# A hybrid retention and attention block on 8 cores: own tiles reordered, four filler banks in the retention, first x^T copy and own loads moved

### Which function is being tuned?

```python
def _bidir_retention(q, k, v, log_decay):
    fwd = _retention_dir(q, k, v, log_decay[0], True)
    bwd = _retention_dir(jnp.flip(q, 1), jnp.flip(k, 1), jnp.flip(v, 1), log_decay[1], False)
    return fwd + jnp.flip(bwd, 1)
...
    h = _rmsnorm(x, norm_g)
    proj = jnp.einsum('bsd,de->bse', h, w_in)
    rq, rk, rv, rg, aq, ak, av, ag, mr, ma = _split_columns(proj)
...
    ret = _group_norm(_bidir_retention(rq, rk, rv, ret_log_decay))
    y_r = jnp.einsum('bse,ed->bsd', jax.nn.silu(rg) * ret, w_ret_o)
    att = _window_attention(aq, ak, av, attn_sink)
    y_a = jnp.einsum('bse,ed->bsd', jax.nn.silu(ag) * att, w_attn_o)
    merged = jax.nn.sigmoid(mr) * y_r + jax.nn.sigmoid(ma) * y_a
    return x + jnp.einsum('bsd,de->bse', merged, w_out)
```

### What was edited?

- In the state stage ScalarE copies the first x^T behind two squares rather than six, and then does two squares a tile until it is six ahead again.
- SyncE's loads of the own tiles wait for 32 key products.
- In the own stage VectorE updates the backward state ahead of the next mean square, and multiplies the decay tables of a head one tile later than ScalarE makes their exponentials.
- In the retention the fillers take turns in four banks (0, 1, 6, 7) and the outputs have one pair (4, 5), so the outputs of a tile wait for the group norm of the tile before. The outputs come ahead of the second half of the next forward state product. The first uses of these banks in the next stage wait accordingly.

```diff
@@ -274,17 +274,19 @@
             e.activation(out=E1[:, NOWN:NT, h], in_=ctab[:, 0, NOWN:NT], func=AF.Exp, scale=lgrep[:, h:h + 1])
             e.activation(out=E2[:, NOWN:NT, h], in_=ctab[:, 1, NOWN:NT], func=AF.Exp,
                          scale=lgrep[:, 4 + h:5 + h]).then_inc(a_exp, 1)
-        for s in range(1, LEAD):
-            square(s)
+        square(1)
+        done = 2
         for t in range(NO):
             e.wait_ge(t_tp, t + 1)
             if t >= 3:
                 e.wait_ge(t_k, t - 2)
             e.activation(out=xT[t % 3], in_=tpb[t % 2], func=AF.Copy).then_inc(a_xt, 1)
-            if t + LEAD < NO:
-                square(t + LEAD)
-            elif t + LEAD < NO + 3:
-                own_square(e, t + LEAD - NO)
+            while done < NO + 3 and done <= min(t + LEAD, 2 * t + 2):
+                if done < NO:
+                    square(done)
+                else:
+                    own_square(e, done - NO)
+                done += 1
 
     def dve_state(e):
         e.wait_ge(d_small, 16)
@@ -437,6 +439,7 @@
 
     def sp_own(e):
         e.wait_ge(v_w, 1)
+        e.wait_ge(t_k, 32)
         for q in range(NI):
             if q >= 3:
                 e.wait_ge(v_hn, q - 2)
@@ -524,11 +527,11 @@
                 second_values(q - 1)
             if q + 2 < NI:
                 own_normalise(e, q + 2)
+            update(q - 3)
             if q + 3 < NI:
                 own_mean_square(e, q + 3)
-            update(q - 3)
-            if 6 <= q < 10:
-                h = q - 6
+            if 7 <= q < 11:
+                h = q - 7
                 e.wait_ge(a_td, h + 1)
                 e.tensor_tensor(out=tD[0], in0=tD[0], in1=ctab[:, 6, :], op=ALU.mult)
                 e.tensor_tensor(out=tD[1], in0=tD[1], in1=ctab[:, 7, :], op=ALU.mult).then_inc(v_tm, 1)
@@ -648,7 +651,8 @@
     rs = A(47.75, 16, F32)
     nmr = A(47.8125, 16, F32)
     PS_SC, PS_KV = 2, 3
-    PS_O = [[4, 5], [6, 7]]
+    PS_O = [4, 5]
+    PS_R = [0, 1, 6, 7]
     d_wro = sem("d_wro")
     t_kq, a_kq, t_q, a_q, v_q = sem("t_kq"), sem("a_kq"), sem("t_q"), sem("a_q"), sem("v_q")
     a_pf, p_kf, t_kv, t_sc, v_su, v_at = sem("a_pf"), sem("p_kf"), sem("t_kv"), sem("t_sc"), sem("v_su"), sem("v_at")
@@ -697,7 +701,7 @@
     r_place = {g: u for u, g in enumerate(r_order)}
 
     def r_bank(g):
-        return r_place[g] % 2
+        return PS_R[r_place[g] % 4]
 
     def r_seq(kind, i):
 
@@ -705,10 +709,17 @@
 
     def r_free(e, g):
 
-        if r_place[g] < 2:
+        u = r_place[g]
+        if u < 2:
             e.wait_ge(a_ht, NI)
-            return
-        kind, i = r_order[r_place[g] - 2]
+        elif u < 4:
+            e.wait_ge(v_bsu, LAST)
+        else:
+            r_read(e, r_order[u - 4])
+
+    def r_read(e, g):
+
+        kind, i = g
         if kind == "kt":
             e.wait_ge(a_kq, r_seq(kind, i) + 1)
         elif kind == "z":
@@ -719,6 +730,10 @@
             e.wait_ge(v_rg, i + 1)
         else:
             e.wait_ge(a_ro, i + 1)
+
+    def r_last(e, bank):
+
+        r_read(e, [g for g in r_order if r_bank(g) == bank][-1])
 
     def pe_ret(e):
         def kv(n, half):
@@ -751,12 +766,10 @@
             e.wait_ge(v_q, 2 * (n // 2) + 2)
             if n == 0:
                 e.wait_ge(a_bpb, NOWN)
-            if n == 1:
-                e.wait_ge(v_bsu, LAST)
-            if n >= 2:
-                e.wait_ge(a_tn, n - 1)
+            if n >= 1:
+                e.wait_ge(a_tn, n)
             for h in range(4):
-                bank = banks[PS_O[n % 2][h // 2]][:, 256 * (h % 2):256 * (h % 2 + 1)]
+                bank = banks[PS_O[h // 2]][:, 256 * (h % 2):256 * (h % 2 + 1)]
                 vsl = slice(256 * h, 256 * (h + 1))
                 e.matmul(bank, lhsT=ATb[n % 2][:, h, :], rhs=v_tok[:, n, vsl], start=True, stop=False)
                 e.matmul(bank, lhsT=qfT[n // 2 % 2][:, h, n % 2, :], rhs=Pfb[n % 2][:, vsl], start=False, stop=False)
@@ -778,9 +791,9 @@
                     pe_ret_out(e, g[1], banks[r_bank(g)])
                 else:
                     pe_ret_filler(e, g)
+            outputs(i)
             if i + 1 < NOWN:
                 kv(i + 1, 1)
-            outputs(i)
             for g in FB[i]:
                 if g[0] == "ro":
                     r_free(e, g)
@@ -878,7 +891,7 @@
                 e.wait_ge(t_z, n)
             for h in range(4):
                 o = e.activation(out=tn[:, 256 * h:256 * (h + 1)],
-                                 in_=banks[PS_O[n % 2][h // 2]][:, 256 * (h % 2):256 * (h % 2 + 1)],
+                                 in_=banks[PS_O[h // 2]][:, 256 * (h % 2):256 * (h % 2 + 1)],
                                  func=AF.Identity, scale=rs[:, h:h + 1], bias=nmr[:, h:h + 1])
             o.then_inc(a_tn, 1)
 
@@ -954,7 +967,7 @@
             for h in range(4):
                 e.wait_ge(t_o, 4 * n + (h | 1) + 1)
                 e.bn_stats(out=st[:, h, :],
-                           in_=banks[PS_O[n % 2][h // 2]][:, 256 * (h % 2):256 * (h % 2 + 1)]).then_inc(v_st, 1)
+                           in_=banks[PS_O[h // 2]][:, 256 * (h % 2):256 * (h % 2 + 1)]).then_inc(v_st, 1)
             if n >= 1:
                 e.wait_ge(v_nmr, n)
             for h in range(4):
@@ -1143,7 +1156,7 @@
     def filler_free(e, g):
 
         if place[g] < 2:
-            e.wait_ge(a_tn, NOWN)
+            r_last(e, PS_G[place[g]])
             return
         kind, i = order[place[g] - 2]
         if kind == "q":
@@ -1200,8 +1213,9 @@
                     e.wait_ge(v_su, 2 * LAST)
                 elif s == 2:
                     pe_ret_filler(e, ("z", LAST))
-                    e.wait_ge(a_z, NOWN)
-                    e.wait_ge(a_ro, 24)
+                    r_last(e, 0)
+                elif s == 3:
+                    r_last(e, 1)
                 elif s >= 4:
                     e.wait_ge(v_kn, s - 3)
                 for k in range(8):
@@ -1212,6 +1226,8 @@
                 e.wait_ge(v_kn, x + 1)
                 if x >= 2:
                     e.wait_ge(v_kt, x - 1)
+                else:
+                    e.wait_ge(a_tn, NOWN)
                 for c in range(2):
                     o = e.transpose(out=bank_bf(4 + x % 2)[:, c, :], in_=kn[x % 2][:, 128 * c:128 * (c + 1)],
                                     identity=ident)
```

### Where does the old version spend its time?

The page is one execution under the profiler, slowest core; times in us unless marked ns, Lnnn a source line. Parts: engine busy times, 40 slices in busy tenths (PEclk is TensorE's granted clock), DMA queues, the critical chain, the costliest instruction groups (busy, mean ns, idle before and its releaser), DMA issues.

```text
span 1358.1 us, 23338 instructions; the slowest of 8 cores (1352.5 to 1358.1 us)
## 1 busy us (share of the span) xinstructions
PE 1210.0 (89%) x7548; PEld 612.8 (45%) x7548; DVE 719.3 (53%) x1512; ACT 650.4 (48%) x976; POOL 301.1 (22%) x331
## 2 busy tenths in 40 slices
PE   0999999999999997797678888996988989999998
PEld 0555555555555453345445444442434444444443
DVE  4355555555555743445565453454467656576433
ACT  3855555555555254454445555442565554555300
POOL 2211111111100021112122121423134425343110
PEclk9999999999999998898999999999899999999999
DMA  9984444455550145105000027430030000003156
GB/s 185 156 134 63 63 63 63 63 74 70 74 75 6 47 91 112 47 16 78 2 1 1 1 40 126 68 61 0 1 63 1 1 1 1 1 1 63 62 184 250
DMA packets 37189, 81.88 MB, mean 60 GB/s; under 512 B 3408, under 2 KB 6736, under 8 KB 37072
## 3 DMA queue, kind: packets, MB, share of 16 engines
q0 software_dynamic: 29008, 52.50, 26.2%
q1 hardware_dynamic: 8064, 27.89, 6.1%
HBM read 124.48 MB, written 8.39 MB: 98 GB/s over the span
## 4 chain that ended last, share of the span: by engine, by line
PE 75%; DVE 9%; issue 6%; ACT 6%; DMA 2%; POOL 2%; DVEq 0%; ACTq 0%; POOLq 0%
PE ps_all L417 14%; PE ps_all L406 13%; PE ps_all L1173 4%; PE ps_all L1651 4%; PE ps_all L1361 4%; PE ps_all L593 4%; PE ps_all L1396 4%; PE ps_all L1387 4%; PE ps_all L395 4%; PE ps_all L835 3%; PE ps_all L821 3%; PE ps_all L1378 3%; PE ps_all L1208 2%; PE ps_all L813 2%; DMA arena<-x 2%
## 5 line engine op out<-in xcount | busy, mean ns | idle before, releaser
L417 PE MATMUL ps_all<-arena 128*128 128x512 bf16 x896 | 213.3, 381 | 8.8 <-ACT arena L283 8.8
L406 PE MATMUL ps_all<-arena 128*128 128x512 bf16 x896 | 210.9, 379 | 0.0
L283 ACT ACTIVATE arena<-ps_all 128x1024 bf16<-128x1024 bf16 x112 | 114.7, 1024 | 188.9 <-PE ps_all L395 188.0
L349 DVE TENSOR_TENSOR arena<-ps_all,arena 128x512 bf16<-128x512 f32 x112 | 77.4, 691 | 193.7 <-PE ps_all L417 193.7
L417 PEld LDWEIGHTS ps_all<-arena 128*128 128x128 bf16 x896 | 87.6, 98 | 113.6 <-issue 10.7
L246 POOL DMA_DIRECT2D arena<-x x112 | 59.4, 533 | 335.8 <-ACT arena L264 333.2
L264 ACT ACTIVATE arena<-arena 128x1024 bf16<-128x1024 bf16 x112 | 117.6, 1050 | 9.2 <-DMA arena<-x 9.1
L406 PEld LDWEIGHTS ps_all<-arena 128*128 128x128 bf16 x896 | 83.2, 98 | 80.9 <-issue 0.2
L1419 ACT ACTIVATE arena<-ps_all 128x1024 bf16<-128x1024 f32 x96 | 97.6, 1021 | 28.6 <-PE ps_all L1332 28.4
L593 PE MATMUL ps_all<-arena 128*128 128x512 bf16 x384 | 96.4, 406 | 3.1 <-ACT arena L449 3.1
L395 PE MATMUL ps_all<-arena 128*128 128x128 bf16 x896 | 69.3, 221 | 21.7 <-ACT arena L264 21.7
(11 more groups left out here) (166 smaller groups left out, 1839.2 us busy)
## 6 DMA issues: line engine op xcount, KB each, us to landing
arena<-x POOLq DMA_DIRECT2D x112, 256.0 KB, 9.1
arena<-x SPq DMA_DIRECT2D x34, 512.0 KB, 4.5
arena<-w_in POOLq DMA_DIRECT2D x4, 2048.0 KB, 17.5
out<-arena SPq DMA_DIRECT2D x16, 512.0 KB, 3.5
arena<-w_in POOLq DMA_DIRECT2D x3, 1024.0 KB, 12.7
arena<-w_in POOLq DMA_DIRECT2D x1, 3072.0 KB, 26.2
arena<-w_in POOLq DMA_DIRECT2D x8, 256.0 KB, 10.2
arena<-w_ret_o POOLq DMA_DIRECT2D x1, 2048.0 KB, 19.4
```

The lines of the kernel that those rows point to most:

```text
L283: e.activation(out=xT[t % 3], in_=tpb[t % 2], func=AF.Copy).then_inc(a_xt, 1)
L406: o = e.matmul(banks[PS_J[u % 3]], lhsT=xr[s % RX][:, 128 * b:128 * (b + 1)], rhs=kp[s % RK], start=(j == 0), stop=(j == 7))
L417: o = e.matmul(banks[PS_K[s % 2]], lhsT=xT[s % 3][:, k, :], rhs=w_kg[:, k, :], start=(k == 0), stop=(k == 7))
```

### How fast was the old version?

| what | us |
|---|---|
| median of three runs | 1361.29 |
| the profiled execution: its own time, and its span | 1359.63, 1358.1 |
| TensorE busy, share of the span | 1210.0, 89% |
| first key product (L417) starts at, idle before it, waiting for the copy L283 | 32.58, 8.85 |
| one copy L283, one square L264 in the steady part of the start | 1.02, 1.05 |
| own stage: waits of L605 for VectorE L500 | 21.9 |
| own stage: distance of the L605 groups at 569.56 and 576.58 | 7.0 |
| retention: all waits of TensorE for another engine | 43.7 |
| of it for VectorE L924, L915 (gate and query fillers) | 15.7, 5.1 |
| of it for ScalarE L853, L841, L859, L850 (fillers) | 4.6, 4.5, 1.6, 0.6 |
| of it for VectorE L941, GpSimd L1004 | 10.3, 1.3 |
| group norm on ScalarE (L880), a tile | 1.93 |
| granted clock 530 to 550, 600 to 700, 700 to 780 | 0.79, 0.93, 1.00 |

### What was expected?

TensorE, busy for 89% of the span, was taken to bound the kernel. Own tiles, retention and start summed as 1361 - 24 - 30 - 3 = 1304, stated as 1307 us, between 1290 and 1326 us.

### Did it help?

The kernel now needs 4.3% less time.

The changed kernel takes 1301.97 us (median), against 1360.59 us for the kernel before on the same chip. The ratio is 0.957, with a 95% interval of 0.955 to 0.960: faster by 58.6 us. I had forecast 1307 us.

A forecast was written before the change was run, and what follows sets the result against it.

The forecast's parts named there:

- Own tiles: Own stage: VectorE's reordering was to save 24 us, about 20 us from long steps and some 4 us from short waits.
- The long steps: Own stage: four tiles' backward products, 12.4 us apart, were to fall to 7 us or less, about 20 us gained.
- the waits of about 0.8 us in the other steps: Own stage: the short waits of the remaining backward-product steps were to go too, some 4 us.
- Retention: Retention stage: 43.7 us of TensorE waits were to fall to 17 us, 27 us gained plus perhaps 3 us of clock.
- the 10.3 us wait of the half-state product: Retention: TensorE's 10.3 us wait for the half-state update was to be mostly covered by outputs placed ahead of that product.
- The price of one output pair: Retention: outputs wait for the previous group norm, about 2 us where no filler stands between, 0.5 us elsewhere.
- The strongest way to the other side: Retention rival: outputs wait some 3 us in each of 16 tiles, leaving about 1345 us; chance of within 2%: 0.08.
- Start: Kernel start: the first key product waited 8.85 us; ScalarE then sets 2.17 us a tile, so only 3 us gained.

### Why was the prediction right, and where a step was off?

The change takes 58.6 us (1360.59 to 1301.97 us) where I forecast 54 us (1307 us). The main cause is that TensorE no longer stops for other engines in two stages. The four filler banks with a single output pair took the kernel alone to 1333.29 us, 27.2 us less; the two reorderings of VectorE's program in the own stage took it alone to 1336.83 us, 23.7 us less. With the outputs' new place, the retention part alone gave 30.4 us. The parts add up: 30.4 + 23.7 leaves 4.5 us of the 58.6 for the start, and the own stage does start 4.4 us earlier in the trace. The total came out close in part by luck: in both stages too much was expected of the waits and too little of TensorE's busy time, and the two errors offset each other.

- **Own tiles, forecast 24 us; alone they gave 23.7 us, of which the own stage is 21.5 us. The long steps were right, the short waits were not.** The long steps were put down to the state update standing behind the wait for ScalarE's square, and to VectorE's decay products waiting for the exponentials of the same tile. The trace shows the whole loop inside one tile: VectorE's update behind ScalarE's square, ScalarE's exponentials behind its copy of the updated state, VectorE's decay products behind the exponentials, and the value copy that TensorE wants behind those. With the decay products alone moved to the next tile the kernel took 1344.00 us, 16.4 us less, and the steps of up to 12.4 us became 7.8 to 8.2 us. With the update also ahead of the mean square they are 6.7 to 7.5 us. The long steps were five, of 9.1 to 12.4 us, where the forecast spoke of four of 12.4 us. In the whole change they gave 20.9 us, as forecast (20 us), but 8.2 us of it is TensorE's busy time at a granted clock of 1.00 in place of 0.82, where 4 us had been counted for the clock.
- **The first step that failed: the waits of about 0.8 us in the other steps were to go too, some 4 us.** All steps but the five long ones gave 0.7 us together. The backward products still wait 8.5 us in the changed kernel, 0.5 to 1.3 us each; the short waits had summed to 6.0 us before. They now end mostly with GpSimd's scaling of the keys (4.6 us) in place of VectorE's value copy: GpSimd has to wait for VectorE's mean square, and that for ScalarE's square.
- **Retention, forecast 30 us, measured 31.9 us on the slowest cores, 29.5 us on the average core (right in sum).** TensorE's waits fell from 44.3 to 21.2 us in the stage, 23.1 us where I had counted 27. The rest, 8.8 us where 3 us of clock had been counted, is nearly all TensorE's busy time (180.5 to 172.3 us). Only a part of it can be told apart: with the own tiles alone changed, the retention's program and waits (44.2 us) were the same, and the stage took 1 us less on the average core (2.7 us less when the slowest cores are compared). The mean granted clock of the stage, 0.97 before and 0.98 after, differs too little to account for all of the rest, whose cause stays open. No filler product waits for its bank any more. The Trainium skill (Perfetto Trace Analysis, Optimizing Tensor Performance) says that independent matmul groups should rotate through different PSUM banks, so that one is emptied while the next is computed. The trace agrees: with four filler banks in place of two no filler waits, and the time fell by 27.2 us.
- **The second step that failed: the 10.3 us wait of the half-state product was counted as covered by placing the outputs ahead of it.** The outputs moved alone, with two filler banks, left the kernel at 1359.84 us (ratio 0.999): that wait fell to 2.3 us and the filler waits rose, all waits together from 44.3 only to 42.7 us. On top of four banks the move gave 3.2 us (1333.29 to 1330.09 us): the half-state product's wait fell from 12.3 to 1.3 us and the outputs' wait for the group norm rose from 4.6 to 14.1 us. Most of the same time is spent at another semaphore.
- **The price of one output pair, forecast about 2 us where no filler stands between and 0.5 us elsewhere, measured 16.1 us in 14 waits (right in size).** The three waits where no filler stands between are 2.2 to 2.3 us; the other eleven are 0.2 to 1.7 us, 0.85 us on average. The strongest way to the other side, 3 us for every tile and 1345 us, did not come: behind the last filler ScalarE needs only 1.93 us for the group norm, and TensorE has a half-state product, the scores and mostly one filler to do in that time.
- **Start, forecast 3 us, measured 4.4 us.** The first key product came 9.3 us earlier (32.58 to 23.30 us), but the first state product only 4.5 us (53.96 to 49.51 us). In the kernel before TensorE had no further wait at this point once its first key product ran (a tile every 2.17 us), so its own pace was as long as the ScalarE pace that the forecast named. VectorE's 16 memsets, 8.59 us ahead of the first row weights, took part of it back, and the forecast had no term for them: with them moved into idle time the first state product came at 46.85 us. What is left of the difference goes with waits for ScalarE's copies, 1.9 us there. What the later loads of the own tiles give by themselves was not tried.

### What carries over to other kernels?

Where equal steps of a loop differ in length, follow one long step through all engines; a dependency that comes back to the first engine within one tile (here update, exponentials, products, copy) is cut by using the result one tile later. Moving an instruction out of one wait gives little while the next resource is held as long: count a moved wait as gained only if what runs in its place finds its own buffers free. Here two banks were worth more to the many short groups between the tiles (the query, gate and branch products) than to the outputs, whose reader comes soon after. And compare a stage over all cores before a difference of 2 or 3 us is explained: the same program differed by that much from core to core.

### What did the runs show of the hardware?

- Long waits cost more than their own length. In the kernel before, five steps of the own stage had four waits of 3.6 to 4.1 us for VectorE; the granted clock there was 0.82, and TensorE was busy for 39.3 us. With these waits gone the same five steps had a clock of 1.00 and 31.1 us of busy time for the same products. The Trainium skill (TensorE: Matmul & The Clock Gate, Part 1: The HAM clock gate) has two states of the array's clock, 1.2 GHz when idle and 2.4 GHz when busy. The key and value products of the stage agree: they took between 376 and 634 ns each, 406 ns on average before and 384 ns after. The stage behind it gained little: with the same program and the same waits it took 1 us less on the average of eight cores.
- The granted clock differs between cores that run the same program with the same waits. With the outputs' new place alone, two cores waited 41.9 and 42.8 us in the retention; one had a granted clock of 0.95 and took 225.7 us, the other 0.98 and 219.1 us. The time is that of the slowest core, so this can hide a gain of a few us.
- A group norm on ScalarE (1.93 us a tile) was in part hidden behind TensorE's products with a single pair of banks: 16 tiles cost 16.1 us of waits, while the two banks set free removed some 30 us of filler waits.
